# Mixture-of-experts layers: loops over the experts written out, a second landing buffer for the down matrices, and rows loaded from SyncE's queue

**Profile.** The page is one execution under the profiler, slowest core; times in us unless marked ns, Lnnn a source line. Parts: engine busy times, 40 slices in busy tenths (PEclk is TensorE's granted clock), DMA queues, the critical chain, the costliest instruction groups (busy, mean ns, idle before and its releaser), DMA issues. The chain is left out here.

```text
span 1445.5 us, 17364 instructions
## 1 busy us (share of the span) xinstructions
PE 1254.8 (87%) x6833; PEld 967.7 (67%) x6833; DVE 996.9 (69%) x1061; ACT 709.3 (49%) x640; POOL 125.4 (9%) x189
## 2 busy tenths in 40 slices
PE   6899998798989999999196745899988999999985
PEld 6898888586467766667174644877854767777651
DVE  5885656545568877887778996442465678788857
ACT  4652323103367776677221734631353777777750
POOL 2000000000400000000300030000004000000012
PEclk9999999598999999999598786999989999999997
DMA  9532010242689999999736035351035999999957
GB/s 268 213 101 81 5 63 6 56 161 84 221 317 369 385 383 370 369 381 336 194 56 105 1 34 34 131 192 41 19 117 198 346 379 389 382 381 388 386 194 196
DMA packets 78927, 301.01 MB, mean 208 GB/s; under 512 B 22964, under 2 KB 40752, under 8 KB 66512
## 3 DMA queue, kind: packets, MB, share of 16 engines
q1 hardware_dynamic: 63128, 246.07, 48.8%
q0 software_dynamic: 15744, 54.18, 11.9%
HBM read 264.23 MB, written 33.64 MB: 206 GB/s over the span
## 5 line engine op out<-in xcount | busy, mean ns | idle before, releaser
L726 DVE TENSOR_TENSOR wlo<-raw,whi 128x4096 fp32r<-128x4096 f32 x92 | 406.6, 4421 | 131.0 <-ACT whi L633 131.0
L633 ACT ACTIVATE whi<-raw 128x4096 fp32r<-128x4096 f32 x92 | 333.6, 3628 | 121.8 <-DMA raw<-in_moe_w_down 110.8
L2425 PE MATMUL ps<-whi,xet_lo 128*96 128x512 f32 x528 | 213.2, 404 | 13.8 <-issue 13.2
L2427 PE MATMUL ps<-whi,xet_hi 128*96 128x512 f32 x528 | 208.9, 396 | 0.0
L2426 PE MATMUL ps<-wlo,xet_hi 128*96 128x512 f32 x528 | 208.8, 395 | 0.0
L2425 PEld LDWEIGHTS ps<-whi,xet_lo 128*96 128x96 f32 x528 | 87.2, 165 | 57.8 <-issue 25.0
L2425 PE MATMUL ps<-ft_hi,wlo 128*128 128x288 f32 x384 | 120.5, 314 | 3.3 <-DVE wlo L2170 3.3
L2426 PE MATMUL ps<-ft_lo,whi 128*128 128x288 f32 x384 | 117.4, 306 | 0.0
L2427 PE MATMUL ps<-ft_hi,whi 128*128 128x288 f32 x384 | 117.1, 305 | 0.0
L2427 PEld LDWEIGHTS ps<-whi,xet_hi 128*96 128x96 f32 x528 | 85.9, 163 | 36.6 <-issue 0.2
L2426 PEld LDWEIGHTS ps<-wlo,xet_hi 128*96 128x96 f32 x528 | 86.2, 163 | 33.6 <-issue 1.1
(11 more groups left out here) (463 smaller groups left out, 2128.9 us busy)
## 6 DMA issues: line engine op xcount, KB each, us to landing
raw<-in_moe_w_gate SPq DMA_DIRECT2D x32, 2048.0 KB, 10.0
raw<-in_moe_w_up SPq DMA_DIRECT2D x32, 2048.0 KB, 9.6
raw<-in_moe_w_down SPq DMA_DIRECT2D x32, 2048.0 KB, 10.0
yg<-ysb POOLq DMA_DIRECT2D x32, 384.0 KB, 5.8
xe<-xg POOLq DMA_DIRECT2D x28, 384.0 KB, 9.3
raw<-in_w_in_ab SPq DMA_DIRECT2D x16, 512.0 KB, 6.3
raw<-in_w_out_s SPq DMA_DIRECT2D x4, 2048.0 KB, 8.1
xg<-zeros POOLq DMA_DIRECT2D x4, 1536.0 KB, 14.6
```

The lines of the kernel that those rows point to most:

```text
L633: sa.activation(whi[q][:], raw[q][:], ACT.Copy).then_inc(s(f"hi{q}" + L), 1)
L726: v.tensor_tensor(wlo[q][:], raw[q][:], whi[q][:].bitcast(F32), ALU.subtract).then_inc(s(f"lo{q}" + L), 1)
L2425: te.matmul(out, l_lo, r_hi, start=first, stop=False)
L2427: return te.matmul(out, l_hi, r_hi, start=False, stop=last)
```

**Timings so far.**

| what | value |
|---|---|
| timed runs, median of three | 1447.08 us (1445.15 to 1448.65) |
| profiled execution, first to last instruction | 1445.5 us |
| TensorE matmuls, busy | 1254.8 us (87%) |
| VectorE, busy | 996.9 us (69%) |
| ScalarE, busy | 709.3 us (49%) |
| GpSimd, busy | 125.4 us (9%) |
| DMA moved | 301.01 MB, mean 208 GB/s |
| mean granted TensorE clock | 0.923 |

**Computes.**

```python
D_MODEL, D_EXPERT, N_EXPERTS, DEPTH = 1024, 512, 16, 2

def _moe(x, router_w, router_b, w_gate, w_up, w_down):
    xt = x.reshape(-1, D)
    ...
    # combine: (tokens, experts), two gates per token, the rest zero
    y = jnp.zeros(xt.shape, F32)
    for e in range(N_EXPERTS):
        h = jax.nn.silu(xt @ w_gate[e]) * (xt @ w_up[e])
        y = y + combine[:, e:e + 1] * (h @ w_down[e]).astype(F32)
    return y.reshape(Bn, T, D).astype(x.dtype)

def reference(...):
    for l in range(DEPTH):
        # mixer of layer l (RG-LRU and HGRN2, or S5), then LayerNorm
        ...
        y = _post_norm(y, _moe(y, router_w, router_b, moe_w_gate[l], moe_w_up[l], moe_w_down[l]),
                       ln_ffn_g[l], ln_ffn_b[l])
```

**Change tried.** The loops `Fori` of the middle experts become plain Python loops on TensorE, ScalarE, VectorE, GpSimd and SyncE. A fourth landing buffer `raw3` takes the down matrices of odd experts, so that a down load waits for the `lo` of two experts back, and the last one no longer uses the gate buffer. The experts' rows are loaded from SyncE's queue in place of GpSimd's, between the weights. Three semaphores outside the experts are merged with others (`kd` into `bd`, `spl` into `prep`).

```diff
+        raw.append(at("raw3", [P, CHUNK], YT_AT + 4 * CHUNK))
...
+        def down_home(e):
+
+            return 2 + e % 2 if isinstance(e, int) else 2
...
-            for q in range(3):
-                load(q, 0, 0)
-            load(0, 1, 1)
-            load(1, 1, 1)
-            with sp_.Fori(1, E - 1) as e:
-                load(0, e + 1, e + 1)
-                load(1, e + 1, e + 1)
-                load(2, e, e)
-
-            sp_.wait_ge(s("lo0" + L), E)
-            sp_.dma_start(raw[0][:].rearrange("p (k n) -> p k n", k=4), w3[2][:, E - 1]).then_inc(s("ld0" + L), 16)
+            def up_weights(q, e):
+                sp_.wait_ge(s(f"lo{q}" + L), e)
+                fetch(q, q, e)
+
+            def down_weights(e):
+                if e >= 2:
+                    sp_.wait_ge(s("lo2" + L), e - 1)
+                fetch(down_home(e), 2, e)
+
+            def rows(e):
+
+                sp_.wait_ge(s("p_xt" + L), e)
+                sp_.dma_start(xe[0:CAP, :], xg[e * CAP:e * CAP + CAP]).then_inc(s("xe" + L), 16)
+
+            for q in range(2):
+                sp_.wait_ge(s("lo_done"), (9 + q, 20 + 2 * q)[l])
+                fetch(q, q, 0)
+            sp_.wait_ge(*mixed[l])
+            down_weights(0)
+            down_weights(1)
+            up_weights(0, 1)
+            up_weights(1, 1)
+            down_weights(2)
+            up_weights(0, 2)
+            sp_.wait_ge(s("sent"), 32 * NT * l + 32 * NT)
+            rows(2)
+            up_weights(1, 2)
+            for e in range(3, E):
+                rows(e)
+                if e >= 4:
+                    down_weights(e - 1)
+                up_weights(0, e)
+                up_weights(1, e)
+            down_weights(E - 1)
...
-            load_x(2)
-            with pool.Fori(2, E - 1) as it:
-                load_x(it + 1)
-                store_y(it - 2)
-            for it in range(E - 3, E - 1):
+            for it in range(E - 1):
                 store_y(it)
...
-            with act.Fori(2, E - 1) as it:
+            for it in range(2, E - 1):
                 step(it)
             step(E - 1, nxt=False)
-            act.wait_ge(s("ld0" + L), 16 * E + 16)
+            last = down_home(E - 1)
+            act.wait_ge(s(f"ld{last}" + L), 16 * (E // 2))
...
-            with dve.Fori(2, E - 1) as it:
+            for it in range(2, E - 1):
                 step(it)
...
-            with pe.Fori(1, E - 1) as it:
+            for it in range(1, E - 1):
                 step(it)
```

More of the change, by code:

```diff
@@ L561, in experts_sp, with fetch @@
                   a["moe_w_down"][l].rearrange("e (p k) n -> p e k n", p=P)]
[L563 to L571, removed]
+            def fetch(home, q, e):
                 src = w3[q][:, e:e + 1] if isinstance(e, int) else w3[q][:, bass.ds(e, 1)]
@@ L573, in load @@
                 src = src.rearrange("p e k n -> p (e k) n")
-                sp_.dma_start(raw[q][:].rearrange("p (k n) -> p k n", k=src.shape[1]), src
-                              ).then_inc(s(f"ld{q}" + L), 16)
-            for q in range(3):
-                load(q, 0, 0)
-            load(0, 1, 1)
-            load(1, 1, 1)
-            with sp_.Fori(1, E - 1) as e:
-                load(0, e + 1, e + 1)
-                load(1, e + 1, e + 1)
-                load(2, e, e)
-            sp_.wait_ge(s("lo0" + L), E)
@@ L588, in experts_sp @@
-            sp_.dma_start(raw[0][:].rearrange("p (k n) -> p k n", k=4), w3[2][:, E - 1]).then_inc(s("ld0" + L), 16)
+                sp_.dma_start(raw[home][:].rearrange("p (k n) -> p k n", k=src.shape[1]), src
+                              ).then_inc(s(f"ld{home}" + L), 16)
+            def up_weights(q, e):
[5 more added lines that the diff above has]
+                fetch(down_home(e), 2, e)
@@ L592, in experts_sp @@
                     for q in range(3):
-                        load(q, it % E, it, extra[q])
+                        sp_.wait_ge(s(f"lo{q}" + L), it + extra[q])
+                        fetch(q, q, it % E)
                 sp_.wait_ge(*((s("rounds_over"), 1), (s("comb"), NT + 1))[l])
@@ L629, in hi @@
             def hi(q, it, done, landed=16):
-                act.wait_ge(s(f"ld{q}" + L), it * 16 + landed)
+                home = down_home(it) if q == 2 else q
+                act.wait_ge(s(f"ld{home}" + L), 16 * (it // 2) + 16 if q == 2 and isinstance(it, int) else it * 16 + landed)
                 if not (isinstance(it, int) and it == 0):
                     act.wait_ge(s(done + L), it)
-                sa.activation(whi[q][:], raw[q][:], ACT.Copy).then_inc(s(f"hi{q}" + L), 1)
+                sa.activation(whi[q][:], raw[home][:], ACT.Copy).then_inc(s(f"hi{q}" + L), 1)
             def xt_hi(it):
@@ L698, in experts_act @@
                 half = slice(CHUNK // 2 * h_, CHUNK // 2 * h_ + CHUNK // 2)
-                sa.activation(whi[0][:, half], raw[0][:, half], ACT.Copy).then_inc(s("hi0" + L), 1)
+                sa.activation(whi[0][:, half], raw[last][:, half], ACT.Copy).then_inc(s("hi0" + L), 1)
             act.wait_ge(s("p_ht" + L), E)
@@ L713, in experts_act @@
                     xt_hi(it)
-                    hi(0, it, "p_d", 32)
+                    hi(0, it, "p_d")
                     hi(1, it, "p_u")
@@ L717, in experts_act @@
                     ht_hi_(it)
-                    hi(2, it, "p_d", 0)
+                    hi(2, it, "p_d", 16 - 8 * E)
                     y_ev(it)
@@ L725, in lo @@
                 dve.wait_ge(s(f"hi{q}" + L), it + (1 + done))
-                v.tensor_tensor(wlo[q][:], raw[q][:], whi[q][:].bitcast(F32), ALU.subtract).then_inc(s(f"lo{q}" + L), 1)
+                home = down_home(it) if q == 2 else q
+                v.tensor_tensor(wlo[q][:], raw[home][:], whi[q][:].bitcast(F32), ALU.subtract).then_inc(s(f"lo{q}" + L), 1)
             def xt_lo(it):
@@ L763, in experts_dve @@
                 half = slice(CHUNK // 2 * h_, CHUNK // 2 * h_ + CHUNK // 2)
-                v.tensor_tensor(wlo[0][:, half], raw[0][:, half], whi[0][:, half].bitcast(F32),
+                v.tensor_tensor(wlo[0][:, half], raw[last][:, half], whi[0][:, half].bitcast(F32),
                                 ALU.subtract).then_inc(s("lo0" + L), 1)
@@ L805, in xt @@
             def xt(it):
-                if isinstance(it, int):
+                if isinstance(it, int) and it == 1:
                     pe.wait_ge(s("r_exp"), 5 * l + 5)
@@ L1149, in s5_sp @@
             u_load(NT - 1)
-            sp_.wait_ge(s("kd"), 1)
+            sp_.wait_ge(s("bd"), 6)
             sp_.wait_ge(s("m_zero"), 2)
@@ L1219, in s5_pool @@
             pool.wait_ge(s("bd"), 5)
-            g.tensor_tensor(ksb[0:g2, :, 0:GC], ksb[0:g2, :, 0:GC], d_eye, ALU.add).then_inc(s("kd"), 1)
+            g.tensor_tensor(ksb[0:g2, :, 0:GC], ksb[0:g2, :, 0:GC], d_eye, ALU.add).then_inc(s("bd"), 1)
             pool.wait_ge(s("s5_fill"), 16 + 16)
@@ L2050, in gates @@
                 act.wait_ge(s("lru_act"), 4 * j + 1)
-                act.wait_ge(s("spl"), 1)
+                act.wait_ge(s("prep"), 2)
                 sc_.activation(t_[:], t_[:], ACT.Tanh, scale=spl4[:, j:j + 1]).then_inc(s("lru_act"), 1)
@@ L2207, in _ @@
                                         op0=ALU.mult, op1=ALU.add))
-            v.tensor_scalar(spl4[:], sp[:, 1, :], 4.0, None, ALU.mult).then_inc(s("spl"), 1)
+            v.tensor_scalar(spl4[:], sp[:, 1, :], 4.0, None, ALU.mult).then_inc(s("prep"), 1)
             link(v.tensor_tensor(lbs[:, 2, :], lbs[:, 0, :], lbs[:, 1, :], ALU.add))
```

**Predicted.** It took DMA loads at 385 GB/s, with TensorE close beside, to bound the kernel. Early down loads (10.9 us) and loop entries (perhaps 2), against 1 to 2 us of fetches, gave about 11 us less: 1436 us, range 1424 to 1448.

**Effect.** The kernel needs nearly the same time, 0.46% more.

The changed kernel takes 1453.72 us, the median of 18 runs (1447.13 to 1463.62), beside 1447.67 us for the kernel before in 18 runs of the same comparison (1441.30 to 1453.13). The ratio is 1.0046, with a 95% interval of 1.0031 to 1.0060: slower by 6 to 7 us. The profiled execution took 1451.12 us and spans 1449.6 us.

The account below looks back on a forecast made before the run.

Parts of the forecast that it names:

- The pace was put down to bytes: Middle experts: loading 7.08 MB per expert at 385 GB/s takes 18.4 us, explaining the 18.5 us pace; the change moves the same bytes.
- ScalarE's wait for the down matrix: 57.9 us in 240 us of the experts' stretch should nearly vanish, but as slack, not time, since TensorE hardly waits for it.
- The early 2 MB load: Second down matrix loaded at a layer's start, where the DMA is not full: worth 5.4 us per layer, 10.9 in two.
- room for 10.9 us: The early down load's claimed gain over both layers, at 5.4 us per layer.
- the other limit that the prediction named: TensorE, busy 59.16 of 60 us in the middle of a layer, close beside the DMA limit.
- TensorE's "issue" gaps: Gaps at the loops' heads, 13.9 us, should mostly go; loads take most back, loop entries perhaps give 2 us.
- Written-out code, fetched through DMA engines that are already full: Strongest slower case: instruction fetches pause TensorE, 11 us less the early load's gain; slower by over 0.2% had chance 0.14.
- 0.4 us for each of 28 passes: Assumed fetch cost of the written-out passes in the slower case, 11 us in all.
- that 1452: Kernel time in us for the slower case, with written-out fetches and rows queued behind 2 MB loads.
- Rows in the weights' queue: Clause of the slower case: rows queued behind 2 MB loads, together with written-out fetches giving 1452 us.

**Why the prediction was wrong.**

The prediction was 1436 us, 11 us faster; measured was 0.46% slower, 1453.72 against 1447.67 us. The main cause is the move of the experts' rows to SyncE's queue, in front of the weights: with that one part undone the kernel took 1443.84 us, ratio 0.9986 (0.9973 to 1.0000), against 1.0046 (1.0031 to 1.0060) with it. The prediction's sum had no term for this move: it reckoned with the same bytes before and after, and so put it at nothing. The gain that should have outweighed such a loss, that of the second down buffer, is only about 0.3%: with the rows back on GpSimd's queue and TensorE's loop kept the kernel took 1438.50 us, against 1443.56 us for the kernel before beside it. The rest of the change, the two merged semaphores outside the experts included, stayed in the kernel of 1443.84 us, so without the move it makes nothing slower.

- **The pace was put down to bytes (7.08 MB per expert at 385 GB/s). This step failed.** 385 GB/s was not the most that the DMA engines can do: with SyncE issuing the loads in the order down, gate, rows, up the same bytes moved at 392 and 395 GB/s in 60 us, and at 387 and 389 over 440 to 620 and 1160 to 1340 us (379 and 383 in the kernel before). Nor does a full share fix the rate: at a DMA share of 1.00 or 1.01, stretches of 60 us moved 395 GB/s there, and as little as 365 in the kernel before with its loops written out. The reverse was seen too: with the gate load ahead of the down load the DMA share was 0.96 and the kernel took 1473.09 us, 1.8% longer. What fits the traces is the round trip of a landing buffer that holds one load, until it is free for the next: the load, 3.63 us on ScalarE, 4.42 us on VectorE, and the next issue. Averaged over the loads issued in 440 to 660 and 1155 to 1375 us, the changed kernel's gate load took 10.63 us, and 18.86 us passed from issue to issue; with the gate load ahead of the down load it was the up load with 11.53 us, and 19.68 us passed. The rest, 8.23 and 8.15 us, is the two engines' work and the handing over, and for the buffer that limits it lies between 8.1 and 8.5 us in the kernel before and the other variants as well. With the rows back on GpSimd's queue 18.54 us passed from gate issue to gate issue: 0.32 us less, which over 26 passes is an estimated 8 us, the size of the 0.6% between the two kernels. The DMA engines are close to full as well, so a landing time is itself partly a time in the queue. That the round trip sets the pace is argued from these traces; no run gave the gate or the up matrix a second buffer.

- **ScalarE's wait for the down matrix was to vanish and to be worth nothing by itself. This was right.** It was 57.9 us in 440 to 680 us and is gone. ScalarE waits 19.7 us for the gate and 19.6 us for the up matrix instead: the second buffer took the down matrix out of the limit, and the gate's and the up matrix's single buffers took its place.

- **The early 2 MB load was to be worth 5.4 us per layer. This step failed.** The load did move into the quiet stretch before the experts. Two lines of the stretches, the kernel before and then the changed one (the last number is GB/s):

```profile
330.00:380.00 50.00, 42.40 (x172) 26.00 (x171) 35.97 (x93) 16.44 (x12) 6.29 (x2) 0.86 0.27 99
```

```profile
330.00:380.00 50.00, 42.38 (x173) 26.07 (x173) 35.64 (x93) 16.34 (x12) 5.97 (x2) 0.86 0.38 138
```

  39 GB/s more over 50 us is 2 MB. But no later load starts earlier for it, since each waits for its own buffer: ScalarE takes up the up matrix of expert 3 at 436.07 us before and at 436.43 us after. A transfer that is done early gains nothing where a round trip sets the pace. Nor was there room for 10.9 us in the full stretches, as TensorE, the other limit that the prediction named, was nearly full itself. Its busy time over 440 to 620 and 1160 to 1340 us together, in the kernel before, the changed one, and the one of 1438.50 us:

```profile
sum 360.00, PE 352.75 PEld 251.33 DVE 291.10 ACT 258.78 POOL 19.72; mean PE 176.37 PEld 125.66 DVE 145.55 ACT 129.39 POOL 9.86
```

```profile
sum 360.00, PE 347.59 PEld 247.29 DVE 287.44 ACT 251.65 POOL 10.17; mean PE 173.80 PEld 123.64 DVE 143.72 ACT 125.82 POOL 5.09
```

```profile
sum 360.00, PE 356.74 PEld 254.13 DVE 295.62 ACT 266.84 POOL 19.74; mean PE 178.37 PEld 127.07 DVE 147.81 ACT 133.42 POOL 9.87
```

  TensorE was idle for 7.25 us of these 360 before (8.4 us with the 60 us that follow each of the two stretches), for 12.41 after the change, and for 3.26 in the kernel of 1438.50 us. There TensorE's own work is all but the whole pace.

- **TensorE's "issue" gaps were read as the cost of the loops' heads. This was wrong.** With no loop left they grew from 13.9 to 20.6 us, and the pause of 3.81 us before the second expert is the same in both kernels. They are waits for the low part of the next expert's rows, which VectorE makes behind the gate's low part: ready at 514.20 us, TensorE's weight load at 514.26, and so for 13 of the 15 gaps before and all 16 after. In the changed kernel they show how late the gate landed, and their growth, 6.7 us, is the loss as TensorE sees it (6.05 us between the medians).

- **Written-out code, fetched through DMA engines that are already full, was the strongest way to a slower kernel, priced at 11 us and, with late rows, 1452 us in all. Its size came true, but not in this kernel.** The price, 0.4 us for each of 28 passes, came from no row, and that 1452 lies near the measured 1453.72 us is luck. Writing out the loops alone made the kernel before 10.9 us slower, and TensorE's loop alone does all of that (1456.22 us, ratio 1.0089). In the changed kernel, with TensorE's loop put back, the instruction packets went and the time stayed (1.0042). So it is not what made this change slow. Why it costs where the down matrix has one buffer, and whether the packets or TensorE's timing do it, stays open.

- **Rows in the weights' queue had a clause there, as rows that come late behind 2 MB loads. It was the other way round.** They land in 4.2 us (median of 440 to 680 us), early by far for a use a whole expert later, and the weights behind them come late: gate and up took 10.6 and 10.7 us on average, against 10.4 and 10.3 with the rows on GpSimd's queue. Issuing only the down load before the rows changed nothing (1.0040); issuing the gate load before them too brought most of the loss back (1.0010, 0.9991 to 1.0030). How the rest divides between the rows' place and the kind of queue isn't settled. The Trainium skill's page "DMA: Bandwidth & Descriptors", section "Issuing engines are not separate DMA queues", says that all issuing engines' DMAs run on the same 16 engines, and that issuing from several engines at once saves only the sequencer's time to issue. The first shows here too (in the kernel before, SyncE's queue took 86.4% of the 16 engines' time from 440 to 680 us and GpSimd's 12.4%), but the "only" doesn't hold in this kernel: the rows' queue made a difference of 0.6%, for the most part because it decides what the rows stand in front of.

**What to carry to other kernels.**

Before a load is called a matter of bandwidth, follow one landing buffer round: issue, landing, last reader, next issue. If that closes on the time of one pass, a second buffer for one of several such tensors only hands the limit to the next one, and bytes moved early are worth nothing. Ask also how much idle time the busiest engine has left: no load order can give back more than that. In a queue that issues in order, small transfers that aren't urgent belong behind the load with the shortest slack, or on another queue.

**What the runs showed of the hardware.**

A short pause of TensorE cost more than its length. After the longest gap between 440 and 680 us of the changed kernel, 1.95 us, matmuls that follow each other in 0.23 us come 0.43 us apart (start, length; gap in brackets):

```profile
588.96 0.39 PE L2447 MATMUL ps<-wlo,ht_hi 128*96 128x512 f32 x1
589.19 0.40 PE L2448 MATMUL ps<-whi,ht_hi 128*96 128x512 f32 x1
...
591.53 0.44 PE L2446 MATMUL ps<-whi,xet_lo 128*96 128x512 f32 x1 [1.95 <-issue]
...
592.67 0.63 PE L2447 MATMUL ps<-wlo,xet_hi 128*96 128x512 f32 x1
593.10 0.63 PE L2448 MATMUL ps<-whi,xet_hi 128*96 128x512 f32 x1
```

The spacing is back at 0.26 us after 595.66 us. The stretch around it:

```profile
560.00:620.00 60.00, 58.05 (x264) 41.29 (x263) 48.42 (x20) 40.72 (x23) 1.51 (x3) 0.97 0.94 364
```

The granted clock is 0.97 there, 1.00 in the stretches beside it, and 0.50 from 592.30 to 595.70 us: eight matmuls came at the spacing of the lower of the two levels, 1.2 GHz, which cost some 1.6 us (8 times 0.43 less 0.23). The same followed the gap of 2.44 us in the second layer (0.50 from 1309.10 to 1312.50 us), and did not follow the gaps of 1.49 and 1.46 us, where the stretches read 1.00. In the kernel before the longest pause of TensorE was 0.77 us in 440 to 680 us and 0.64 us in 1160 to 1400 us, and the clock stayed at 1.00 there. How much of the two times 1.6 us, an estimate, reached the kernel's time is not shown, since TensorE had no wait at the expert behind either of them.
